# Spreading and gathering a depthwise convolution's rows between SBUF tiles, by groups of 8 channels

## The edit

A spread becomes 16 transfers from `ust` to `U2`, one for each group of 8 channels (128 runs of 320 bytes), and a gather 32 transfers from `cq` to `cm`, one for each group and half (128 runs of 128 bytes). The tensors `ud` and `zd` in DRAM go, and ScalarE issues no gathers any more: SyncE issues all of both kinds, in a fixed order. Where an engine waited for a store into `ud`, it waits for a convolution instead. The load of the second 512 tokens comes in two halves with a semaphore each. The small row parameters (`pr0`) are loaded after the fourth token load, and what needs them moves to step 15.

```diff
     def spread(c):
         sp.wait_ge(s["s_us"], c + 1)
-        rows = k.ud[c * 128:(c + 1) * 128, :]
-        sp.dma_start(out=rows, in_=k.ust[c % 4][:, :, :, :].rearrange("p q j n -> p (q j n)")
-                     ).then_inc(s["d_ud%d" % (c % 4)], 16)
-        sp.wait_ge(s["d_ud%d" % (c % 4)], 16 * (c // 4 + 1))
         if c >= 3:
             sp.wait_ge(s["s_conv"], 4 * (c - 2))
-        sp.dma_start(out=k.U2[c % 3][:, :, :], in_=rows.rearrange("(g c) (q f) -> (c q) g f", c=8, q=16)
-                     ).then_inc(s["d_u2%d" % (c % 3)], 16)
+        for g in range(16):
+            sp.dma_start(out=k.U2[c % 3][:, g, :],
+                         in_=k.ust[c % 4][8 * g:8 * g + 8, :, :, :].rearrange("p q j n -> p q (j n)")
+                         ).then_inc(s["d_u2%d" % (c % 3)], 16)
+
+    def gather(c):
         sp.wait_ge(s["s_y"], 4 * (c + 1))
-        for hf in range(2):
-            half = k.zd[hf, c * 128:(c + 1) * 128, :]
-            sp.dma_start(out=half.rearrange("(g c) (q f) -> (c q) g f", c=8, q=16),
-                         in_=k.cq[c % 2][:, :, hf * 64:(hf + 1) * 64]).then_inc(s["d_zs"], 16)
...
         sp.wait_ge(s["s_wm"], 4 * (c + 1))
-        sp.dma_start(out=k.cm[:, c, :].rearrange("p (h f) -> p h f", h=2),
-                     in_=k.zd[:, c * 128:(c + 1) * 128, :].rearrange("h p f -> p h f")).then_inc(s["d_cr"], 16)
-
+        for g in range(16):
+            for hf in range(2):
+                sp.dma_start(out=k.cm[8 * g:8 * g + 8, c, hf * 1024:(hf + 1) * 1024].rearrange("c (q f) -> c q f", q=16),
+                             in_=k.cq[c % 2][:, g, hf * 64:(hf + 1) * 64]).then_inc(s["d_cr%d" % (c % 2)], 16)
...
-    for c in range(KC):
+    for c in range(3):
         spread(c)
-    gather_out(6)
-    gather_in(6)
-    gather_out(7)
+    gather(0)
+    spread(3)
+    gather(1)
+    spread(4)
+    gather(2)
+    gather(3)
+    spread(5)
+    gather(4)
+    spread(6)
+    gather(5)
+    spread(7)
+    gather(6)
+    gather(7)
     turn_kq(0)
-    gather_in(7)
...
+def load_xt1(k, half):
+    k.nc.gpsimd.dma_start(
+        out=k.xo_bf[:, 4 * half:4 * half + 4, 512:1024],
+        in_=k.xoT[512 * half:512 * half + 512, 512:1024].rearrange("(k p) n -> p k n", p=128),
+    ).then_inc(k.s["d_xt1%d" % half if half else "d_xt1"], 16)
...
# GpSimd, at the start and ahead of the first centring
-    load_xt(k, 1)
+    load_xt1(k, 0)
+    load_xt1(k, 1)
...
-            po.wait_ge(s["d_cr"], 128)
+            po.wait_ge(s["d_cr0"], 2048)
+            po.wait_ge(s["d_cr1"], 2048)
...
-    po.wait_ge(s["d_ud0"], 32)
-    po.wait_ge(s["d_ud1"], 32)
+    po.wait_ge(s["s_conv"], 21)
...
# TensorE, glu(g) and conv(e)
+        if (c, t) == (0, 1):
+            for half in range(2):
+                if half:
+                    pe.wait_ge(s["d_xt11"], 16)
+                for part in range(2):
+                    for kk in range(4 * half, 4 * half + 4):
+                        mm = product(part, kk)
...
-            pe.wait_ge(s["d_u2%d" % (c % 3)], 16 * (c // 3 + 1))
+            pe.wait_ge(s["d_u2%d" % (c % 3)], 256 * (c // 3 + 1))
...
# ScalarE, after a step's squares
-        if g in OUT_AT:
-            gather_out(OUT_AT[g])
-        if g in IN_AT:
-            gather_in(IN_AT[g])
-    ac.wait_ge(s["d_ud0"], 32)
-    ac.wait_ge(s["d_ud1"], 32)
+    ac.wait_ge(s["s_conv"], 21)
...
# VectorE, glu(g) and bias(e)
-            ve.wait_ge(s["d_ud%d" % (c % 4)], 16)
+            ve.wait_ge(s["s_conv"], 4 * (c - 4) + 1)
...
-            ve.wait_ge(s["d_zd"], 32 * (c - 1))
+            ve.wait_ge(s["d_cr%d" % (c % 2)], 512 * (c // 2))
```

More of the change, by code:

```diff
@@ L110 @@
 STAT_AFTER = {1: [24, 25], 2: [26], 3: [27], 9: [28, 29], 10: [30], 11: [31]}
-OUT_AT = {CONV_STEP[4 * c + 3] + 1: c for c in range(6)}
-IN_AT = {CONV_STEP[4 * c + 3] + 3: c for c in range(6)}
 WPW_AT = (20, 21, 22, 23, 24, 26, 28, 31)
@@ L177, in declare @@
     k.hv_in = dt("hv", [128, 2], F32, kind="ExternalInput").ap()
-    k.ud = dt("ud", [D, 2560], BF16, kind="Internal").ap()
-    k.zd = dt("zd", [2, D, 1024], BF16, kind="Internal").ap()
     k.wfb = dt("wfb", [16, 128, 4096], BF16, kind="Internal").ap()
@@ L357, in declare @@
     k.s = {name: nc.alloc_semaphore(name) for name in (
-        "d_pv d_init d_cb d_dwa d_dwb d_dwc d_xt0 d_xt01 d_xt02 d_xt03 d_xt1 d_xt2 d_xt3 d_xn0 d_xn1 d_xn2 d_xn3 d_xh "
+        "d_pv d_init d_pr0 d_cb d_dwa d_dwb d_dwc d_xt0 d_xt01 d_xt02 d_xt03 d_xt1 d_xt11 d_xt2 d_xt3 d_xn0 d_xn1 d_xn2 d_xn3 d_xh "
         "d_wgl0 d_wglx d_wgl1 d_wgl2 d_wgl3 "
-        "d_ud0 d_ud1 d_ud2 d_ud3 d_u20 d_u21 d_u22 d_zd d_zs d_cr d_wpw d_wqkv0 d_wqkv1 d_wg d_wg7 d_kq0 d_kq1 d_att d_at0 d_at1 d_at2 d_at3 d_pr d_wout d_pre "
+        "d_u20 d_u21 d_u22 d_cr0 d_cr1 d_wpw d_wqkv0 d_wqkv1 d_wg d_wg7 d_kq0 d_kq1 d_att d_at0 d_at1 d_at2 d_at3 d_pr d_wout d_pre "
         "d_w0 d_w1 d_w2 d_w3 d_w4 d_h1T0 d_h1T1 d_xo0 d_xo1 d_y0 d_y1 d_y2 d_y3 s_pool "
@@ L421, in program_sp @@
     sp.dma_start(out=k.posi[:, :], in_=k.pos_tm[:, :]).then_inc(s["d_init"], 16)
-    sp.wait_ge(s["d_xt03"], 16)
-    sp.dma_start(out=k.pr0[:, 0:128], in_=k.prow[0:1, 0:128].broadcast_to([128, 128])).then_inc(s["d_init"], 16)
-    sp.dma_start(out=k.pr0[:, 128:384], in_=k.prow[0:1, 4224:4480].broadcast_to([128, 256])).then_inc(s["d_init"], 16)
+    sp.wait_ge(s["d_xt3"], 16)
+    sp.dma_start(out=k.pr0[:, 0:128], in_=k.prow[0:1, 0:128].broadcast_to([128, 128])).then_inc(s["d_pr0"], 16)
+    sp.dma_start(out=k.pr0[:, 128:384], in_=k.prow[0:1, 4224:4480].broadcast_to([128, 256])).then_inc(s["d_pr0"], 16)
@@ L439, in gather_out @@
-    def gather_out(c):
-        sp.wait_ge(s["s_y"], 4 * (c + 1))
-        for hf in range(2):
-            half = k.zd[hf, c * 128:(c + 1) * 128, :]
-            sp.dma_start(out=half.rearrange("(g c) (q f) -> (c q) g f", c=8, q=16),
-                         in_=k.cq[c % 2][:, :, hf * 64:(hf + 1) * 64]).then_inc(s["d_zs"], 16)
-    def gather_in(c):
-        sp.wait_ge(s["d_zs"], 32 * (c - 5))
+        for g in range(16):
+            sp.dma_start(out=k.U2[c % 3][:, g, :],
+                         in_=k.ust[c % 4][8 * g:8 * g + 8, :, :, :].rearrange("p q j n -> p q (j n)")
+                         ).then_inc(s["d_u2%d" % (c % 3)], 16)
@@ L695, in program_pool @@
             ahead += 1
-    po.wait_ge(s["d_zd"], 192)
-    po.wait_ge(s["d_zs"], 64)
     po.wait_ge(s["s_stat"], 32)
@@ L782, in product @@
                              start=(kk == 0), stop=(kk == KC - 1))
-        if (c, t) == (0, 0):
+        if (c, t) == (0, 1):
[5 more added lines that the diff above has]
+                        mm = product(part, kk)
+        elif (c, t) == (0, 0):
             for quarter in range(4):
@@ L1069, in square @@
                       scale=1.0).then_inc(s["s_ysq"], 1)
[L1071 to L1082, removed]
     def tables():
@@ L1251, in vectors, with products @@
         ve.wait_ge(s["s_cst"], 1)
-        ve.wait_ge(s["d_init"], 64)
+        ve.wait_ge(s["d_init"], 32)
         own.mark(ve.tensor_copy(out=k.posf[:, :], in_=k.posi[:, :]))
+        ve.tensor_scalar(out=k.pvh[:, :], in0=pv[:, 16:40], scalar1=0.5, scalar2=None, op0=ALU.mult)
+    def products():
+        ve.wait_ge(s["d_pr0"], 32)
         ve.tensor_tensor(out=k.lq[:, 0:64], in0=k.pr0[:, 128:192], in1=k.pr0[:, 192:256], op=ALU.mult)
@@ L1259, in vectors @@
         ve.tensor_scalar(out=k.sg04[:, :], in0=k.pr0[:, 0:128], scalar1=0.5 * (1.0 - LAM_INIT), scalar2=None, op0=ALU.mult)
-        ve.tensor_scalar(out=k.pvh[:, :], in0=pv[:, 16:40], scalar1=0.5, scalar2=None, op0=ALU.mult)
     def angles(n):
@@ L1406, in program_dve @@
             vectors()
+        if g == 15:
+            products()
         if 2 <= g < 8:
@@ L1414, in program_dve @@
     ve.wait_ge(s["s_trig"], 2)
-    ve.wait_ge(s["d_ud1"], 32)
+    ve.wait_ge(s["s_conv"], 21)
     def rope(u):
```

## What the kernel has to compute

```
glu = glu + b_glu[l]
ga, gb = jnp.split(glu, 2, axis=-1)
u = ga * jax.nn.sigmoid(gb)
u = causal_depthwise_conv(u, dw_kernel[l], dw_bias[l])   # 31 taps, each channel by itself
u = jax.nn.silu(layer_norm(u, conv_ln_g[l], conv_ln_b[l]))   # over the 1024 channels
conv = jnp.einsum('bsc,cd->bsd', u, w_pw2[l]) + b_pw2[l]
```

## The kernel as it stood

| | before |
|---|---|
| time, median of 3 runs | 1689.58 us (1686.49 to 1837.3) |
| the profiled execution: its time | 1702.49 us |
| its span, slowest core | 1701.4 us |
| spans of the eight cores | 1675.4 to 1701.4 us |
| TensorE busy | 1599.5 us (94%) |
| VectorE, ScalarE, GpSimd busy | 898.3, 778.3, 413.9 us |
| DMA queue of SyncE (q1), share of 16 engines | 23.5% |
| DMA queue of ScalarE (q10), share | 1.8% |
| DMA queue of GpSimd (q0), share | 19.7% |
| TensorE busy, 0 to 50, 50 to 100, 100 to 150 us | 31.55, 37.61, 49.54 us |
| TensorE busy, 150 to 200, 200 to 250 us | 41.54, 37.21 us |

### Its profile

The page is one execution under the profiler, slowest core; times in us unless marked ns, Lnnn a source line. Parts: engine busy times, 40 slices in busy tenths (PEclk is TensorE's granted clock), DMA queues, the critical chain, the costliest instruction groups (busy, mean ns, idle before and its releaser), DMA issues.

```text
span 1701.4 us, 41839 instructions; the slowest of 8 cores (1675.4 to 1701.4 us)
## 1 busy us (share of the span) xinstructions
PE 1599.5 (94%) x15136; PEld 996.3 (59%) x15136; DVE 898.3 (53%) x2505; ACT 778.3 (46%) x993; POOL 413.9 (24%) x949
## 2 busy tenths in 40 slices
PE   5989687989999999999999999999999999999997
PEld 2456463467777767777777777666444444444443
DVE  2745354255655656647566475656461671671625
ACT  0312135657666666666666666677320220220210
POOL 2000037333433434334343343312000000000000
PEclk9989898989999999999999999999999999999999
DMA  9789872042522425235252020262646556546541
GB/s 136 113 181 175 149 136 40 1 67 41 97 46 39 86 36 89 54 52 89 36 88 46 12 45 11 46 168 70 210 150 180 167 173 181 167 146 179 170 173 74
DMA packets 168809, 175.15 MB, mean 103 GB/s; under 512 B 136608, under 2 KB 147360, under 8 KB 159776
## 3 DMA queue, kind: packets, MB, share of 16 engines
q1 hardware_dynamic: 120352, 103.08, 23.5%
q0 software_dynamic: 21856, 63.09, 19.7%
q10 hardware_dynamic: 26400, 6.29, 1.8%
HBM read 179.95 MB, written 34.60 MB: 126 GB/s over the span
## 4 chain that ended last, share of the span: by engine, by line
PE 79%; DMA 9%; DVE 5%; issue 4%; ACT 2%; POOL 1%; DVEq 0%; ACTq 0%; POOLq 0%; SPq 0%
PE P L878 14%; PE P L1006 14%; PE P L929 13%; PE P L1037 11%; PE P L908 8%; PE P L887 7%; PE P L851 4%; DMA U<-ud 3%; DMA zd<-cq 3%; PE P L947 2%; PE P L781 2%; DMA xo_bf<-xoT 2%; PE P L1026 2%; DMA ud<-usu 1%; DMA ud<-ust 1%
## 5 line engine op out<-in xcount | busy, mean ns | idle before, releaser
L1170 ACT ACTIVATE PT<-P 128x1024 bf16<-128x1024 f32 (+1 forms) x576 | 531.1, 974 | 249.2 <-PE P L908 248.0
L929 PE MATMUL P<-VX,PT 128*128 128x129 bf16 x4352 | 309.2, 221 | 16.1 <-DVE PT L1447 7.1
L929 PEld LDWEIGHTS P<-VX,PT 128*128 128x128 bf16 x4352 | 280.3, 98 | 52.9 <-issue 21.8
L878 PE MATMUL P<-wqkv,xo_bf 128*128 128x384 bf16 x1024 | 198.0, 329 | 3.9 <-DVE rb L1441 2.9
L908 PE MATMUL P<-KQ 64*128 64x128 bf16 x4352 | 183.2, 218 | 11.2 <-ACT PT L1170 5.1
L1437 DVE CAST VX<-P 128x128 bf16<-128x128 f32 x224 | 65.2, 291 | 223.3 <-PE P L878 220.8
L660 POOL TENSOR_TENSOR kq<-ra,rb 128x128 bf16<-128x128 f32 (+1 forms) x256 | 110.1, 430 | 260.9 <-DVE rb L1441 260.6
L908 PEld LDWEIGHTS P<-KQ 64*128 64x128 bf16 x4352 | 128.5, 94 | 45.8 <-issue 12.9
L878 PE MATMUL P<-wqkv,xn 128*128 128x256 bf16 x1024 | 142.9, 275 | 0.3 <-DVE rb L1441 0.3
L781 PE MATMUL P<-xo_bf,wgl 128*128 128x512 bf16 x512 | 124.9, 403 | 19.1 <-DMA xo_bf<-xoT 18.4
L878 PEld LDWEIGHTS P<-wqkv,xo_bf 128*128 128x128 bf16 x1024 | 92.0, 98 | 65.2 <-issue 6.4
(11 more groups left out here) (148 smaller groups left out, 2107.7 us busy)
## 6 DMA issues: line engine op xcount, KB each, us to landing
W<-wfb SPq DMA_DIRECT2D x26, 1024.0 KB, 6.7
Wb<-wfb SPq DMA_DIRECT2D x26, 1024.0 KB, 6.2
wfb<-w_ff POOLq DMA_DIRECT2D x16, 1024.0 KB, 8.8
Wc<-wfb SPq DMA_DIRECT2D x12, 1024.0 KB, 6.4
xo<-xown POOLq DMA_DIRECT2D x16, 512.0 KB, 3.9
y<-h POOLq DMA_DIRECT2D x16, 512.0 KB, 3.9
wqkv<-w_qkv POOLq DMA_DIRECT2D x8, 768.0 KB, 7.4
U<-ud SPq DMA_DIRECT2D x8, 640.0 KB, 8.8
```

The lines of the kernel that those rows point to most:

```text
L878: mm = pe.matmul(P8[:, u.bank, c0:384], block_tokens(k, kk, u.i), k.wqkv[u.h % 2][:, kk, c0:384], start=(kk == 0), stop=(kk == KC - 1))
L929: mm = pe.matmul(P8[:, 4 + b.jj % 2, c * 129:(c + 1) * 129], pt[:, c, i * 128:(i + 1) * 128], k.VX[b.h % 2][:, sl, 0:129], start=(b.first ...
L1170: ac.activation(out=k.PT[b.n % NP][:, :, 0:n], in_=P8[:, 2 * b.buf:2 * b.buf + 2, 0:n], func=AF.Exp, bias=0.0, scale=0.125).then_inc(s["s_ ...
```

## Expected

In the first 250 us TensorE was taken as bound partly by its own work, partly by waits on data. Terms of -11 (stall), -5 (ScalarE), -2 (halved token load) and +8 (last gathers) gave about -10 us: 1680 us, range 1655 to 1715.

## On the chip

Change in run time: +4.7%.

The changed kernel takes 1770.97 us (median of 4 runs, 1765.75 to 1803.5) against 1690.84 us for the kernel before on the same chip. The ratio is 1.047, with a 95% interval of 1.044 to 1.050: 80 us slower. Ratios and intervals leave out executions in which the chip granted the cores of one die a lower clock, as in the one of 1803.5 us. The range of the prediction ended at 1715 us.

What follows compares the result with a forecast made beforehand.

Steps and rivals of the forecast that it cites:

- An issue costs 0.42 us from one to the next, 6.7 us for a spread and 13.4 us for a gather.: On SyncE: 0.32 us an issue plus a gap of a tenth; 16 issues a spread, 32 a gather, 2 us more to land.
- the 29 us of the prediction: First 250 us: the time in which chunks now come, set against 48 us of SyncE a chunk at 1.0 us a transfer.
- The convolution's longest stall, 11.2 us, goes, and the first chunk waits about 9 us in place of 22.7.: First chunk's convolution on TensorE: direct spreads replace two dependent transfers; counted as 11 us gained.
- Later spreads gain nothing and lose nothing behind a gather.: Later chunks, spreads behind a gather in SyncE's order: up to 22 us against 18.5, counted as nothing.
- ScalarE is freed of 14.4 us.: First 250 us: ScalarE no longer held by its stores of depthwise outputs; 5 us of the 14.4 counted as gain.
- The last two gathers cost 5 to 8 us more.: Stage end, before the centring: SyncE alone issues two gathers; 5 us lost and maybe 3 more, counted as 8.
- The way it might end on the other side, 1.0 us an issue and 1785 us,: SyncE needs 48 us a chunk against 29, some five chunks lose 19 us each; slower by over 2% had chance 0.16.

## Review

### Why the prediction was wrong

The main cause of the 80 us: the change gives one engine, SyncE, 384 transfers to issue, in a stage in which its transfers had taken about 170 us (70.59 to 242.56 us), and each issue holds it for 0.61 us, 0.65 us from one to the next. That is 250 us by the product; it took 271 us, from 64.18 to 335.12 us, without a pause, and the layer norm of the convolution branch can't begin before the last gather. In five kernels with 256 to 384 such issues on SyncE, the product behind the layer norm started 28.6 to 29.2 us after SyncE's last gather issue, wherever that fell between 259 and 335 us. With 96 of the same transfers issued by GpSimd instead, the kernel took 1717.6 us; with 128 of the gathers left out, 1694.3 us; with the gathers carrying an eighth of their bytes and all 384 issues, 1771.5 us. So it is the time of the issues on one engine. It is not the bytes; and it is not the order of spreads and gathers, as the kernels with 96 issues moved and with 128 left out kept that order.

- **An issue costs 0.42 us from one to the next, 6.7 us for a spread and 13.4 us for a gather.** This is the step that failed. The 0.32 us were read from a store to DRAM whose two sides count 128 rows; a direct transfer goes from SBUF to SBUF with 8 partitions on one side, and takes 604 ns at least. Which of the two differences makes it dearer was not separated: the same rows loaded from DRAM with 128 on both sides took 319 ns at least and 442 ns in the median. By the measured 0.65 us a spread is 10.4 us and a gather 20.8 us, 31 us for a chunk. In the kernel before the chunks' stores were issued from 70.59 to 221.01 us, 21.5 us apart in the mean; the 29 us of the prediction hold for the later chunks alone. So 31 against 29 us understates it: in the changed kernel SyncE has no pause from the first spread on. At 0.42 us a chunk would have been 20 us, about what SyncE needed with half of the gathers left out (20.8 us by 0.65 us an issue), and that kernel took 1694.3 us. The Trainium skill, on its page "DMA: Bandwidth & Descriptors", section "Why a DMA increments its semaphore by 16 and not by 1", states that a transfer issued by SyncE runs on the largest number of DMA engines, at most 16, that divides the outer dimension of both sides (8 here), and that the issuer writes the rest of the semaphore's increment itself. No run here shows the number of engines or that write, or that the write is what makes an issue dearer.
- **The convolution's longest stall, 11.2 us, goes, and the first chunk waits about 9 us in place of 22.7.** The longest wait for spread rows rose to 21.3 us. The first convolution came 20.4 us after the first spread began to be issued (64.18 to 84.59 us), where the prediction had this time shrink from 22.7 us to about 9. TensorE's own wait there fell from 11.2 to 8.9 us. The first 32 issues took 27.03 us, single ones up to 3.11 us; GpSimd's loads were on the DMA engines then (share 0.64 between 50 and 100 us), which is the likely reason and was not tested. The convolution did start 8.7 us earlier than before, but 6.4 us of that were there when the spread was issued, at 64.18 instead of 70.59 us; the halved token load and the later parameters are upstream of that, and were not run apart.
- **Later spreads gain nothing and lose nothing behind a gather.** They lost: the waits for spread rows rose from 28.6 to 56.3 us, and VectorE waited 56.9 us for gathers to leave `cq`, against 6.0 us before, a wait that the prediction didn't have.
- **ScalarE is freed of 14.4 us.** It was, but no gain shows: its wait for TensorE's projections rose from 124.5 to 152.7 us.
- **The last two gathers cost 5 to 8 us more.** They took 41.84 us of issuing behind the spread of the last chunk, and the centring started at 341.31 instead of 256.14 us. The sum put one gather of 13.4 us behind the last input and some 5 us for the one ahead of it, where two are 26.9 us by its own 0.42 us, and it put that input near 244 us, where VectorE in the kernel before had written it by 239.5 us. It also had no term for the transposing transfer that SyncE issues behind the gathers and for which GpSimd waited 22.7 us before it centred.
- **The way it might end on the other side, 1.0 us an issue and 1785 us,** had the mechanism that came, a chunk's issues outlasting the time between chunks. All that is slower by over 2% got a chance of 0.16; a price near 0.6 us, between 0.42 and 1.0, was never put into the sum. That its 1785 us lie near the measured 1771 us is in part luck, as its price was too high and it set it against 29 us a chunk.

A part of the change was good. With the direct spreads alone (and the halved load and later parameters), and the gathers through DRAM as they were, the kernel took 1677.7 us, 0.992 of the kernel before (0.988 to 0.996), which is under the 2% that a verdict asks for: 128 issues are 83 us of SyncE, which it has. Which of the three parts gives the 0.8% was not run.

### What to carry to other kernels

Before a large transfer is cut into many, multiply the number of issues by the price of one, on the engine that will issue them, and set the whole against the length of the stage, and not one piece alone against the longest time between two pieces; sum spreads and gathers if one engine issues both, and look at what must wait for the last, other transfers of the same issuer among it. Take the price from an issue of the same shape and source, for here a direct one, with 8 partitions on one side, held SyncE for 607 ns in the median, and one from DRAM with 128 on both sides for 442 (604 and 319 ns at the least). Here all engines and the DMA were less busy than before while one issuer's instructions stood end to end in the timeline; a second issuer and fewer issues brought the time down, fewer bytes did not.

### What the runs showed of the hardware

- An issue's price did not depend on its bytes: medians of 607 ns for 128 runs of 320 bytes, 609 ns for 128 runs of 128 bytes, and 609 ns for 128 runs of 16 bytes.
- The same 128 runs of 320 bytes into the same tile were issued in 319 ns at least and 442 ns in the median when they came from DRAM, but 16 of them still took 8.17 to 12.20 us. One load of all 16 groups at once, 2048 such runs, was issued in 371 ns.
- GpSimd's issue of such a transfer cost as much as SyncE's, 601 ns in the mean of 96. The Trainium skill, same page, section "Issuing engines are not separate DMA queues", says that issuing from several engines saves only the time to initiate a transfer, usually small beside the transfer itself. For one transfer the trace agrees: about 0.6 us to issue, and 2.5 us in the median (2.0 to 4.9) from issue to landing for the 96. But the issues of one engine came one after another, and moving 96 of them off SyncE was worth 53 us.
